# Moving a depthwise width-3 convolution from diagonal matmuls to ScalarE and DVE in a gMLP/conv/pool decoder kernel

### What does this kernel compute?

```python
def conv_mixer(bg, cg, xb, buf, conv_w, conv_b):
    # depthwise causal width-3 convolution on C*xb, gated by B; buf: (B, CONV_W-1, D_B)
    t = xb.shape[1]
    z = cg * xb
    zp = jnp.concatenate([buf.astype(z.dtype), z], axis=1)
    y = conv_b + sum(conv_w[k] * zp[:, k:k + t] for k in range(CONV_W))
    return bg * y, zp[:, -(CONV_W - 1):]

def trunk_layer(x, ...):
    u, v, bg, cg, xb, xc, gates = jnp.split(x @ w_in, IN_SPLITS, axis=-1)
    ha, vn = chunk_mixer(u, v, lnv_g, lnv_b, w_spatial, b_spatial)
    hb, new_conv = conv_mixer(bg, cg, xb, buf_conv, conv_w, conv_b)
    hc, new_pool = pool_mixer(xc, buf_pool, pos0, w_pool, pool_scale)
    ...
    merged = gt[:, :, 0] * (ha @ w_proj_a) + gt[:, :, 1] * (hb @ w_proj_b) + gt[:, :, 2] * (hc @ w_proj_c)
    h = layer_norm(ALPHA * x + merged @ w_o, ln1_g, ln1_b)
    f = jnp.square(jax.nn.relu(h @ w_ff1)) @ w_ff2
    out = layer_norm(ALPHA * h + f, ln2_g, ln2_b)
```

### What was edited?

The convolution's three diagonal matmuls and the diagonal weight tiles (with the 24 DVE operations per layer that make them) are gone. ScalarE now computes `w0 * z + bias` into the `ftmp` buffer that held C, two DVE operations add the other two taps in place, and a last DVE operation multiplies by the gate, which it reads from its PSUM bank; the copy of the gate to SBUF is gone. The gate's matmul group comes third in an item instead of first. `z` is kept in f32. The work of an item is issued right behind its projections, not an item later, and an item takes three PSUM banks instead of four.

```diff
-    zbuf = sb("zbuf", [128, 3, 514], BF16)
-    zsb = sb("zsb", [128, 8, SP_, 3], BF16)
+    zbuf = sb("zbuf", [128, 3, 514])
+    zsb = sb("zsb", [128, 8, SP_, 3])
...
-        def diags(self):
-            for c in range(8):
-                for k3 in range(3):
-                    dve_ts(diag[:, c, k3, :], ident[:, :], pv(self.l2, PV_CW0 + k3, c), None, ALU.mult, None,
-                           [cst], [dgb])
-
...
-            lc0.diags()
...
-        pendB = []
-
         def b_conv(item):
-            (c, w, t0, n, zsrc, zbufs, by, fbg) = item
-            pe_group([(pcols(by, 0, n), diag[:, c, k3, :], zsrc(k3), k3 == 0, k3 == 2)
-                      for k3 in range(3)], zbufs + [dgb], [bank[by]])
-            dve_stt(hv[:, c, t0:t0 + n], pcols(by, 0, n), pv(l, PV_CB, c), ftmp[:, fbg, 0:n],
-                    ALU.add, ALU.mult, [bank[by], ftb[fbg], cst], [HB[(c, w)]])
+            (c, w, t0, n, zsrc, zb_, f, bbg) = item
+            fa = ftmp[:, f, 0:n]
+            act(fa, zsrc(0), AF.Identity, [zb_, cst], [ftb[f]], bias=pv(l, PV_CB, c), scale=pv(l, PV_CW0, c))
+            for k3 in (1, 2):
+                dve_stt(fa, zsrc(k3), pv(l, PV_CW0 + k3, c), fa, ALU.mult, ALU.add, [zb_, ftb[f], cst], [ftb[f]])
+            dve_tt(hv[:, c, t0:t0 + n], fa, pcols(bbg, 0, n), ALU.mult, [ftb[f], bank[bbg]], [HB[(c, w)]])
...
-            sbg = load_unit(w_in[l, :, C_BG + cp * 256: C_BG + (cp + 1) * 256])
             scg = load_unit(w_in[l, :, C_CG + cp * 256: C_CG + (cp + 1) * 256])
             sxb = load_unit(w_in[l, :, C_XB + cp * 256: C_XB + (cp + 1) * 256])
+            sbg = load_unit(w_in[l, :, C_BG + cp * 256: C_BG + (cp + 1) * 256])
...
-                    for su_ in (sbg, scg, sxb):
+                    for su_ in (scg, sxb, sbg):
...
-                    bbg, bcg, bxb = bks
-                    fcg = ft_next()
-                    act(ftmp[:, fcg, 0:n], pcols(bcg, 0, n), AF.Copy, [bank[bcg]], [ftb[fcg]])
-                    fbg = ft_next()
-                    act(ftmp[:, fbg, 0:n], pcols(bbg, 0, n), AF.Copy, [bank[bbg]], [ftb[fbg]])
-                    by = bank1()
+                    bcg, bxb, bbg = bks
+                    f = ft_next()
+                    act(ftmp[:, f, 0:n], pcols(bcg, 0, n), AF.Copy, [bank[bcg]], [ftb[f]])
...
-                    pendB.append(item)
-                    if len(pendB) > 1:
-                        b_conv(pendB.pop(0))
-        while pendB:
-            b_conv(pendB.pop(0))
+                    b_conv(item)
...
         merge_branch(l, 1, HB, w_pb, False, MG)
-        if new_layer:
-            new_layer.diags()
```

More of the change, by code:

```diff
@@ L226, in build_nc @@
     ftmp = sb("ftmp", [128, NFT, 512])
-    zbuf = sb("zbuf", [128, 3, 514], BF16)
-    zsb = sb("zsb", [128, 8, SP_, 3], BF16)
+    zbuf = sb("zbuf", [128, 3, 514])
+    zsb = sb("zsb", [128, 8, SP_, 3])
     xctm = sb("xctm", [128, 4, D], BF16)
     xccar = sb("xccar", [128, D], BF16)
-    zcar = sb("zcar", [128, 8, 2], BF16)
+    zcar = sb("zcar", [128, 8, 2])
     stage = sb("stage", [128, 2, D])
@@ L242, in build_nc @@
     WsS = sb("WsS", [128, 4, SP_], BF16)
-    diag = sb("diag", [128, 8, 3, 128], BF16)
     Bias2 = sb("Bias2", [128, 8, 128])
@@ L278, in build_nc @@
     lcst = Buf("layer_consts")
-    dgb = Buf("diag")
     smallb = [Buf(f"small{i}") for i in range(8)]
@@ L789, in build_nc @@
                         state["zb"] += 1
-                        dve_tt(zbuf[:, zi, 2:2 + n], ftmp[:, fcg, 0:n], pcols(bxb, 0, n), ALU.mult,
-                               [ftb[fcg], bank[bxb]], [zbb[zi]])
+                        dve_tt(zbuf[:, zi, 2:2 + n], ftmp[:, f, 0:n], pcols(bxb, 0, n), ALU.mult,
+                               [ftb[f], bank[bxb]], [zbb[zi]])
                         if w == 0:
@@ L801, in build_nc @@
                             else:
-                                dve_tt(zsf[:, c, SP_:SP_ + 2], ftmp[:, fcg, n - 2:n], pcols(bxb, n - 2, 2),
-                                       ALU.mult, [ftb[fcg], bank[bxb]], [zsfb])
+                                dve_copy(zsf[:, c, SP_:SP_ + 2], zbuf[:, zi, 512:514], [zbb[zi]], [zsfb])
                         prev_z = zi
-                        item = (c, w, t0, n, (lambda k3, zi=zi, n=n: zbuf[:, zi, k3:k3 + n]), [zbb[zi]], by, fbg)
+                        item = (c, w, t0, n, (lambda k3, zi=zi, n=n: zbuf[:, zi, k3:k3 + n]), zbb[zi], f, bbg)
                     else:
[L807 to L811, removed]
-                    pendB.append(item)
-                    if len(pendB) > 1:
-                        b_conv(pendB.pop(0))
-        while pendB:
-            b_conv(pendB.pop(0))
+                        dve_tt(zsb[:, c, :, 2], ftmp[:, f, 0:n], pcols(bxb, 0, n), ALU.mult,
+                               [ftb[f], bank[bxb]], [zsbb])
+                        dve_copy(zsf[:, c, 0:SP_], zsb[:, c, :, 2], [zsbb], [zsfb])
+                        item = (c, w, t0, n, (lambda k3, c=c: zsb[:, c, :, k3]), zsbb, f, bbg)
+                    b_conv(item)
         def conv_rows_out():
```

### Where does the old version spend its time?

How to read it: one execution, slowest core, us unless ns; L and a number is a source line. 1 busy time by engine, 2 the same in 40 slices (tenths; PEclk the granted TensorE clock), 3 DMA queues, 4 the chain that set the end, 5 groups by cost and what they waited for, 6 DMA issues and landing times.

```text
span 2788.6 us, 40668 instructions; the slowest of 8 cores (2785.2 to 2788.6 us)
## 1 busy us (share of the span) xinstructions
PE 2628.1 (94%) x14996; PEld 1268.0 (45%) x14996; DVE 1096.2 (39%) x2019; ACT 755.8 (27%) x1471; POOL 266.1 (10%) x320
## 2 busy tenths in 40 slices
PE   6699999899999999899989999999999999997997
PEld 3344454344444445444444445544444444543443
DVE  2522305533572341633463232263337323154336
ACT  3011152411321115422241113351114111523112
POOL 1011000010011110111010100101001111000000
PEclk9799999999999999999999999999999999998999
DMA  8654455374595553648585454646658555454442
GB/s 146 122 69 56 68 66 72 43 109 61 114 170 66 70 78 46 79 62 120 84 189 78 61 69 62 80 59 84 84 76 178 69 72 75 55 76 61 61 61 76
DMA packets 312949, 231.79 MB, mean 83 GB/s; under 512 B 7602, under 2 KB 298674, under 8 KB 312724
## 3 DMA queue, kind: packets, MB, share of 16 engines
q0 software_dynamic: 299968, 186.26, 51.3%
q1 hardware_dynamic: 12788, 42.94, 4.6%
HBM read 397.51 MB, written 19.87 MB: 150 GB/s over the span
## 4 chain that ended last, share of the span: by engine, by line
PE 85%; DVE 5%; issue 4%; DMA 4%; ACT 2%; SPq 0%; DVEq 0%; ACTq 0%; POOLq 0%
PE ps L338 84%; DMA ring<-w_ff 2%; DVE R L375 2%; PE ps L346 1%; DVE R L372 1%; DMA R<-x_p 1%; ACT B L358 1%; DVE stage L375 0%; DVE mv L375 0%; DMA maskt<-c_mask 0%; DVE B L361 0%; ACT ftmp L358 0%; DVE sm L365 0%; ACT T L358 0%; ACT stage L358 0%
## 5 line engine op out<-in xcount | busy, mean ns | idle before, releaser
L338 PE MATMUL ps<-T,ring 128*128 128x512 bf16 (+1 forms) x7040 | 1337.1, 341 | 39.0 <-ACT T L358 18.9
L338 PEld LDWEIGHTS ps<-T,ring 128*128 128x128 bf16 x7040 | 594.6, 98 | 707.0 <-issue 73.5
L358 ACT ACTIVATE ftmp<-ps 128x512 f32<-128x512 f32 x720 | 350.5, 513 | 1507.2 <-PE ps L338 1500.2
L338 PE MATMUL ps<-ring,B 128*128 128x512 bf16 x2720 | 602.0, 381 | 17.9 <-DVE B L361 9.1
L361 DVE TENSOR_TENSOR B<-ftmp,ps 128x512 bf16<-128x512 f32 (+1 forms) x480 | 275.2, 584 | 498.0 <-ACT ftmp L358 306.5
L338 PEld LDWEIGHTS ps<-ring,B 128*128 128x128 bf16 x2720 | 264.1, 98 | 334.1 <-issue 30.0
L338 PE MATMUL ps<-B,ring 128*128 128x512 bf16 (+1 forms) x1920 | 375.4, 337 | 0.0
L361 DVE TENSOR_TENSOR ftmp<-ftmp,ps 128x512 f32<-128x512 f32 x160 | 93.5, 585 | 446.2 <-PE ps L338 446.2
L338 PEld LDWEIGHTS ps<-B,ring 128*128 128x128 bf16 x1920 | 163.1, 97 | 181.4
L338 PE MATMUL ps<-ring,T 128*128 128x512 bf16 x1088 | 241.2, 379 | 3.3 <-ACT T L358 3.3
L317 POOL DMA_DIRECT2D ring<-w_in x128 | 112.7, 883 | 914.5 <-PE ps L338 883.3
(11 more groups left out here) (88 smaller groups left out, 979.0 us busy)
## 6 DMA issues: line engine op xcount, KB each, us to landing
ring<-w_in POOLq DMA_DIRECT2D x112, 512.0 KB, 8.7
ring<-w_ff POOLq DMA_DIRECT2D x64, 512.0 KB, 14.4
ring<-w_ff POOLq DMA_DIRECT2D x32, 1024.0 KB, 10.9
ring<-w_in POOLq DMA_DIRECT2D x16, 1024.0 KB, 10.5
hx<-R SPq DMA_DIRECT2D x17, 512.0 KB, 5.0
R<-hx SPq DMA_DIRECT2D x17, 512.0 KB, 4.2
R<-x_p SPq DMA_DIRECT2D x16, 512.0 KB, 13.6
ring<-w_proj_a POOLq DMA_DIRECT2D x16, 512.0 KB, 14.5
```

The source lines that it names most:

```text
L338: ins = e.matmul(o, l, r, start=st, stop=sp_)
L358: return S.add("act", lambda e: e.activation(out=out, in_=in_, func=func, **kw), reads, writes)
```

### How long did it take before?

| what | value |
|---|---|
| median of 3 runs | 2791.5 us |
| time of the profiled execution | 2790.18 us |
| its span on the slowest core (all cores) | 2788.6 us (2785.2 to 2788.6) |
| PE busy | 2628.1 us, 94% |
| DVE busy | 1096.2 us, 39% |
| ACT busy | 755.8 us, 27% |
| POOL busy | 266.1 us, 10% |
| PE's share of the chain that ended last | 85% |
| granted TensorE clock on that core, mean | 0.976 |
| ACT copy of a 512-column bank to `ftmp`, mean | 513 ns |

### Did it help?

New time over old: 0.9825, so faster.

The changed kernel is faster by 1.75%: the ratio of its time to the time before is 0.9825, with a 95% interval of 0.9808 to 0.9843.

A forecast was written before the change was run, and what follows sets the result against it. The prediction took TensorE, without a gap, to bound branch B. Savings of 41.6 and 1.1 us on diagonal matmuls and 4.7 us at the start sum to 47 us, from 2791.5 to about 2744; forecast 2745 us, range 2731 to 2760.

The forecast's parts named there:

- the three diagonal matmuls: Branch B on TensorE: removing them saves 0.65 us per 512-position item (64) and 0.07 per sample item (16), 41.6 + 1.1 us.
- The start: First layer's diagonal tiles, on the chain that ended last while TensorE has nothing to do: removing them saves 4.7 us.
- the second layer's tiles: Second layer's diagonal tiles, made on DVE beside a busy TensorE: removing them gives nothing.
- the end of the branch: End of branch B: two gate groups of about 1.7 us cover the last item's chain.
- The added chain: Serial DVE and ScalarE work of a branch B item: about 3.5 us, fits into TensorE's 5.18 us, so no wait.
- The DVE operation with a scalar: Two such f32 operations added per branch B item, each about half of 1.28 us.
- ScalarE's operation: In each branch B item, one operation of about 0.5 us replaces one ScalarE copy.
- the gate's bank: PSUM bank in branch B: held longer, but its number is due again only after eight groups, some 14 us.
- The way to slower: Branch B: in-order DVE waits on ScalarE; a 7 us chain would give about 2866 us; slower by over 2%: chance 0.03.

### Why was the prediction right?

The forecast was 2745 us with a range of 2731 to 2760 us, within 2% of before; measured were 2742.66 and 2743.1 us against 2791.2 to 2792.1 us, a ratio of 0.9825 (0.9808 to 0.9843).

**The main cause is TensorE time taken out of a stretch in which TensorE paused only at its very end.** The forecast put 0.65 us on the three diagonal matmuls of each of the 64 items of 512 positions and 0.07 us on those of the 16 sample items, 42.7 us, read from the distance between the starts of matmul groups. With matmuls of the same size put into the changed kernel, reading constant data and writing where nobody reads, the kernel took 2786.4 us, 43.5 us more than without them, and branch B became 42.6 us longer over its four passes. The change itself shrank branch B, with the three gate groups behind it, from 102.81 to 91.33 us in the first pass, on every core, and by 44.8 us over the four passes. The Trainium skill, page "TensorE: Matmul & The Clock Gate", section "Back-to-back issue gap", gives N / 2.4 + 2.5 ns for an isolated matmul at the full clock, 216 ns for 512 columns. The trace has that figure in a stream: 5.18 us for 24 matmuls are 216 ns each, at a granted clock of 1.00. The same section's 131 ns for a sustained stream is not what this kernel shows, and the measured 216 ns decides.

**The listed length of a matmul would have misled.** The diagonal matmuls are listed with 379 ns each; the 192 of them on 512 columns would be 73 us. Their cost on the path is 0.65 / 3 = 0.217 us each, the distance between starts.

**The start was mis-sized, by a shadow.** The forecast counted all 4.7 us that DVE took there for the first layer's diagonal tiles. TensorE's transposes of the convolution state, 1.96 us, had run beside them and then lay open, so that 2.7 us were gained: from DVE's last operation ahead of the tiles to the first matmul of branch A it was 6.30 us before and 3.56 us after. With tiles of 104 of the 128 columns made again and not used, it was 6.00 us. That kernel took 2748.2 us in all, 5 us more, which happens to be the forecast's figure; what the 2 to 3 us beyond the start are is open, and with it whether the second layer's tiles give nothing, as the forecast had it.

**A gain was left out of about the same size, and that is luck.** The convolution had been issued an item late to keep TensorE from waiting for z, but at the end of the branch no next item was left, and TensorE lost about 0.5 us to z in each of the four passes. With no matmuls on z, this wait is gone: 44.8 - 42.7 = 2.1 us. The start brought 2.0 us less than forecast and this wait 2.1 us more, so the sum of 47 us stood close to the 48 us measured.

**The added chain fits, with less room than the forecast gave it.** It put the serial work of an item on DVE and ScalarE at 3.5 us against 5.18 us of TensorE. The trace shows 4.2 us. Two terms were read wrongly, and make 0.5 us of the difference. The DVE operation with a scalar was taken as half of one on 1024 columns (1284 ns); it takes 751 ns, since only the column count halves: the difference of 533 ns for 512 columns leaves an estimated 218 ns that each operation pays whatever its size, and the same operation on 16 columns, at 235 ns, bears it out. ScalarE's operation was put at 0.5 us after a mean of 513 ns that stood as the copy of 512 columns, but mixes those (598 ns) with sample copies of 16 columns (182 ns); the new one, with a scale and a bias from SBUF, takes 813 ns. The Trainium skill, page "ScalarE: Activation LUTs", section "What ACT_TABLE_LOAD costs", has 186 ns + 0.833 ns per column for an operation with immediate scale and bias, and 93 ns more for each operand that is a pointer. By it the copy is 613 ns and the new operation 799 ns; the trace agrees within 3%.

**The banks and the end of the branch.** The forecast gave the gate's bank some 14 us until its number is due again. That holds for eight groups of 512 columns (13.8 us); with a sample item among them it is 5 x 1.73 + 3 x 0.20 = 9.2 us, still above the 4.2 us. At the end of the branch three gate groups, and not two, cover the last chain, 3.66 us in a first pass and 5.18 us in a second. TensorE shows no wait in either place.

**The way to slower was real, and about 1 us an item away** (4.2 us of chain, 5.18 us of TensorE). The forecast named it: a chain on DVE, which runs in order and sits through ScalarE's round trip, longer than an item of TensorE. With two more DVE operations in the chain of each item (5.8 us from z to z) the kernel took 2810.3 and 2812.8 us, 67 to 70 us more than the changed kernel and 0.7% more than before, and on one core TensorE waited 50 us for banks that the last multiplication holds. DVE's busy time alone, 3.3 + 1.6 = 4.9 us for an item of 512 positions, would have fitted into 5.18 us.

**The gate's new place does nothing.** The forecast gave it no term. With the gate projected first and copied by ScalarE as before, and the convolution left on ScalarE and DVE, the kernel took 2741.6 us against 2742.9, the same within the interval.

### What carries over to other kernels?

Where one engine is busy without a gap, as TensorE was here, work moved off it pays in full, at the price that the distance between starts shows. This holds as long as each item's serial chain on the other engines, which keep to the order of their lists, is shorter than the item on the busy engine; count the round trips and fixed costs, and not only the busy time. Size a new operation by a row of the same shape, and not by a mean over shapes or by halving a larger one. When an operation on the chain goes, look for what ran in its shadow: that is what is waited for next.

### What did the runs show of the hardware?

On core 5, TensorE restarted 1.98 us earlier at the start of branch A (102.36 against 104.34 us), and 1.16 us of that was left at its end (the gate groups behind it start at 137.64 against 138.80 us). The windows of both kernels on core 5 (window, its length, PE busy and matmuls, granted clock, DMA share, GB/s) fit that. Before:

```profile
103.00:104.00 1.00, 0.00 (x0) 0.50 0.47 188
104.00:105.00 1.00, 0.66 (x2) 0.50 0.00 0
105.00:106.00 1.00, 1.00 (x4) 0.50 0.00 0
106.00:107.00 1.00, 1.00 (x4) 0.50 0.75 66
107.00:108.00 1.00, 1.00 (x9) 0.84 0.67 266
```

After:

```profile
103.00:104.00 1.00, 1.00 (x3) 0.50 0.36 61
104.00:105.00 1.00, 1.00 (x4) 0.50 0.94 369
105.00:106.00 1.00, 1.00 (x6) 0.50 0.24 94
106.00:107.00 1.00, 1.00 (x6) 0.50 0.00 0
107.00:108.00 1.00, 1.00 (x6) 0.99 0.00 0
```

Both kernels were granted 0.50, the 1.2 GHz level, until about 107 us, and the full clock of 2.4 GHz from there. Ahead of the restart TensorE had stood idle for 3.87 us in the kernel before and for 1.13 us in the changed one. The kernel that had restarted sooner only ran longer at the low clock, so a part of what was saved in front of the restart was lost behind it. This is one core in one execution of each kernel. On other cores it came out otherwise: in the median of the eight cores TensorE restarted 3.0 us earlier and was still 2.9 us ahead at the end of branch A.
